# Ending four stage barriers with a GpSimd clear in place of its drain, and clearing the second overflow weight buffer after the first products

## The chip, the cores and the metric

The kernel runs on one Trainium2 chip, as one program on its 8 NeuronCores. Each core works on its own 2048 positions (plus a halo of 130 positions before them) and the cores exchange nothing. The metric is the device time of the slowest core, in microseconds (us), as the median of several executions.

## What is computed

A two-layer decoder trunk over (2, 8192, 1024) float32 with 16 learned positions in front. The reference, cut to its flow:

```python
for layer in range(DEPTH):                       # DEPTH = 2
    if layer < N_A_LAYERS:
        h = h + short_conv_mixer(rms_norm(h, conv_norm_g[i]), ...)
    else:
        k_band, v_band = shared_kv(h, kv_norm_g, w_kv, pos)
        h = h + sliding_window_attention(rms_norm(h, attn_norm_g[j]), ...)
    h = h + hierarchical_moe(rms_norm(h, ffn_norm_g[layer]), ...)
h = rms_norm(h, final_norm_g)
```

The mixture of experts (MoE) picks one of 4 groups for each token and then 2 of its 8 experts. An expert computes `(silu(t @ w_gate[e]) * (t @ w_up[e])) @ w_down[e]`, with 1024 inputs and 256 hidden columns, and the two outputs are added with their weights.

## The kernel before, in words

The program has five phases, written one after the other, and the functions that queue their work are `phase_conv`, `phase_moe(0)`, `phase_stream`, `phase_moe(1)` and `phase_final`. The residual `h` stays in SBUF throughout. Between two phases stands `barrier` (L237 to L249), four times in all.

**The dispatch.** While the convolution phase and the attention phase (`phase_stream`) run, a router on VectorE, GpSimd and TensorE gives every token two slots, and GpSimd scatters the token's row into the DRAM buffer `xs` by indirect DMAs (`scatter`, L136), two for each block of 128 tokens. Each expert has 160 regular slots (128 plus a tail of 32). Tokens beyond 160 go to overflow slots.

**The MoE phase** walks a fixed list `SEQS` of units: 32 "m" units (an expert's 160 regular slots) and 33 (first layer) or 31 (second layer) "o" units (up to 128 overflow rows of one expert). It begins m0, m1, o0, o1, m2, o2, m3, o3. Which expert an "o" unit belongs to is known only at run time, from the table `o_rw` of weight rows and `o_rx` of token rows. `overflow_dve` (L486 to L528) computes both on VectorE, inside the barrier, after VectorE's own signal. An "o" unit past the real overflow has indices out of range, so its gathers move nothing, but its matmuls are still issued.

**Weights.** The "m" units turn over three slots of `arena`; the first three experts are loaded before the phase begins. The "o" units alternate between the fourth slot, `arena[:, 3, :]`, and a buffer of its own, `wov`. Both are cleared by VectorE before the first gather into them, since rows that a gather leaves out must hold finite numbers. `overflow_dve` clears the fourth slot as its last step (L528), as its room held the table's intermediate values; `wov` is cleared at L1078. Each clear adds one to the semaphore `table`. Unit o_j takes the fourth slot when its running number over both layers is even. The first layer has 33 of them, so in the second layer o0 uses `wov` and o1 the fourth slot, the other way round than in the first layer.

**What GpSimd queues at the start of an MoE phase** (`moe_pool`, from L872): five clears of the overflow token buffers `xo` (L877), then, once the table is there, five gathers of overflow tokens, then `load_wo(0)` and `load_wo(1)`, each behind a wait on `table` for its own buffer's clear, and then the loop over units. A later overflow weight gather waits until the unit two before it is done (`down`). Everything on GpSimd's queue goes in program order. So a wait ahead of `load_wo(0)` holds `load_wo(1)` as well.

**What VectorE does there** (`moe_dve`): `XT_dve` copies transposed token rows from PSUM, `GU_dve(k)` multiplies the up product of unit k with the silu of its gate product into `hd` (L1066), `DN_dve` evacuates the down product. TensorE's order is `XT_pe(0)`, `XT_pe(1)`, `GU_pe(0)`, `XT_pe(2)` and then for each k: `GU_pe(k+1)`, `XT_pe(k+3)`, `DN_pe(k)`; L921 is its transposes, L958 the gate and up products, L981 the down products.

**What follows the other two barriers.** `phase_stream` starts with gathers of the MoE results from `ys` (L132) and plain loads of tables and attention weights on GpSimd's queue; the K and V weights (`wk`, `wv`, L910 and L911) are loaded at the very end of `phase_moe(0)`, ahead of the barrier and without a wait for them there. `phase_final` starts with 12 gathers from `ys`.

**The barrier itself.** GpSimd first waits until the phase's DMAs have landed (all scatters into `xs`, or all writes of `ys`). TensorE, ScalarE and VectorE each issue a drain that adds one to `bar` when their earlier work is done. Then GpSimd adds the fourth, and all five queues, SyncE's among them, wait for it. In the listing the name `S("bar")` is that semaphore.

Of the kernel before, what the change touches and what calls it, by code (L numbers as in the profile page):

```python
# [6 lines left out]
F32 = mybir.dt.float32  # L7
# [67 lines left out]
def build_program():  # L75
    nc = bass.Bass("TRN2", target_bir_lowering=False)
# [30 lines left out]
    with ExitStack() as es:  # L107
        made, spare, start = {}, [], {}

        def S(name):  # L110
            if name not in made:
                fresh = name.rstrip("0123456789") in SOFT or not spare
                made[name] = es.enter_context(nc.semaphore(name)) if fresh else spare.pop()
            return made[name]
# [26 lines left out]
        def sb(stack, name, shape, dt):  # L141
            nsb[0] += 1
            return stack.enter_context(nc.sbuf_tensor("sb%d_%s" % (nsb[0], name), list(shape), dt))
# [2 lines left out]
        gains = sb(es, "gains_sb", [128, 6, 8], F32)  # L146
        ident = sb(es, "ident_sb", [128, 128], F32)
        onesb = sb(es, "onesb", [128, 128], BF16)
        epsb = sb(es, "epsb", [128, 1], F32)
        ps = es.enter_context(nc.psum_tensor("psb", [128, 4096], F32))  # L150
        psum = [ps[:, 512 * i:512 * (i + 1)] for i in range(8)]

# [75 lines left out]
        def gm(l, e):  # L228
            return e + NE * l

        def go(l, j):
            return j + NOV[0] * l
# [3 lines left out]
        def barrier(waits, table=None):  # L236


            nbar[0] += 1
            for name, n in waits:  # L240
                pool.wait_ge(S(name), n)
            nc.tensor.drain().then_inc(S("bar"), 1)
            nc.scalar.drain().then_inc(S("bar"), 1)
            nc.vector.drain().then_inc(S("bar"), 1)
            if table is not None:
                overflow_dve(table)
            nc.gpsimd.drain().then_inc(S("bar"), 1)
            for e in (pe, act, dve, pool, sp):
                e.wait_ge(S("bar"), 4 * nbar[0])  # L249

# [320 lines left out]
        def phase_conv():  # L571
            with ExitStack() as st:
# [218 lines left out]
                conv_act()  # L791
                conv_dve()
                barrier([("sc%d" % q, sc_count(q, NKB)) for q in range(2)], 0)
                retire(("jgate", "jval", "gcs", "gbs", "u", "uhalo", "tap0", "tap1", "tap2", "ymul", "xnA"), NS)
                retire(("wo", "hadd"), 4 * NT0)
                retire(("ssA", "lnA", "rsA"), NT0)

        def phase_moe(l):
            with ExitStack() as st:
# [5 lines left out]
                wov = sb(st, "wov", [128, 6144], BF16)  # L805
# [237 lines left out]
                def XT_dve(k):  # L1043
                    kind, i = seq[k]
                    if kind == "o":
                        n = turn_id[("o", l, i)]
                        dve.wait_ge(S("turn"), n + 1)
                        dve.wait_ge(S("up"), unit_o[(l, i - 3)] + 1 if i >= 3 else 0)
                        nc.vector.tensor_copy(out=xU[go(l, i) % 3][:], in_=ps[:, (n % 2) * 512:(n % 2) * 512 + 512].bitcast(BF16).rearrange("p (c x) -> p c x", c=NCH)
                                              ).then_inc(S("xt_dve"), 1)  # L1050
                    elif i % 4 == 0:
                        n = turn_id[("h", l, i // 4)]
                        pv = ps[:, (n % 2) * 512:(n % 2) * 512 + 512].bitcast(BF16).rearrange("p (c x) -> p c x", c=NCH)
                        dve.wait_ge(S("turn"), n + 1)
                        for r in range(4):
                            dve.wait_ge(S("up"), unit_m[(l, i + r - 5)] + 1 if i + r >= 5 else 0)
                            nc.vector.tensor_copy(out=xT[gm(l, i + r) % 5][:, :, 128:CAP], in_=pv[:, :, 32 * r:32 * r + 32]).then_inc(S("xt_dve"), 1)

                def GU_dve(k):
                    kind, i = seq[k]  # L1060
                    G = G0 + k
                    n = CAP if kind == "m" else 128
                    dve.wait_ge(S("up"), G + 1)
                    dve.wait_ge(S("sil"), G + 1)
                    dve.wait_ge(S("down"), G - 1)
                    nc.vector.tensor_tensor(out=hd[G % 2][:, :, 0:n], in0=ps[:, 1536:1536 + 2 * n].rearrange("p (f x) -> p f x", f=2),  # L1066
                                            in1=sil[G % 2][:, :, 0:n], op=ALU.mult).then_inc(S("hd"), 1)

                def DN_dve(k):
                    kind, i = seq[k]  # L1070
                    if kind == "m":
                        g = gm(l, i)
                        dve.wait_ge(S("down128"), g + 1)
                        dve.wait_ge(S("ym%d" % (g % 2)), 16 * (g // 2))
                        nc.vector.tensor_copy(out=ym[g % 2][:], in_=ps[:, 2048:3072]).then_inc(S("ymc"), 1)  # L1075

                def moe_dve():
                    nc.vector.memset(wov[:].bitcast(F32), 0.0).then_inc(S("table"), 1)  # L1078
                    XT_dve(0)
                    XT_dve(1)  # L1080
                    GU_dve(0)
                    XT_dve(2)
                    for k in range(K):
                        if k + 1 < K:
                            GU_dve(k + 1)
                        if k + 3 < K:
                            XT_dve(k + 3)
                        DN_dve(k)
# [3 lines left out]
                moe_pe()  # L1092
                moe_act()
                moe_dve()
                barrier(ys_landed(l))

        def ys_landed(l):
# [4 lines left out]
        def phase_stream():  # L1102
            with ExitStack() as st:
# [459 lines left out]
                stream_act()  # L1563
                stream_dve()
                barrier([("sc%d" % q, sc_count(q, NKB + 16)) for q in range(2)], 1)

        def phase_final():
# [238 lines left out]
```

## Time and profile before

| | us |
|---|---|
| timed executions, median of 3 | 1833.13 |
| lowest and highest of them | 1831.49 and 1843.5 |
| the profiled execution, slowest core (core 2), first to last instruction | 1829.5 |
| the same, fastest core (core 6) | 1795.3 |
| TensorE busy on the slowest core | 1259.1 (69%) |
| GpSimd busy on the slowest core | 685.8 (37%) |

The profile covers one execution. Its own span is 3.6 us under the median of the timed executions; the rest lies before its first and after its last instruction or is scatter between executions. "POOLq" and "SPq" are the sequencers of GpSimd and SyncE, "PE", "DVE", "ACT" and "POOL" the engines TensorE, VectorE, ScalarE and GpSimd. A drain is an instruction of a sequencer and doesn't count as busy time; it shows in the chain of waits, and as what ended another instruction's idle time.

### The profile page before, as it was taken

The numbers are of one execution on the slowest core, as the hardware profiler recorded it, in microseconds if no ns is written. First come the engines' busy times: TensorE is split into PE (matmuls) and PEld (weight loads), VectorE is DVE, ScalarE is ACT, GpSimd is POOL, SyncE is SP. The second block draws the span as 40 slices with busy tenths as digits, with TensorE's granted clock in tenths as the row PEclk, the third lists the DMA queues.
The fourth block names the chain that finished last, engine by engine and source line by source line (L and its number), as shares of the span: only waits on it lengthen the run. The fifth ranks groups of instructions, "written<-read, shape, count | busy, mean of one in ns | idle before, by whom it ended". The sixth has DMA issues, their size and how long they took to land.

```text
span 1829.5 us, 33754 instructions; the slowest of 8 cores (1795.3 to 1829.5 us)
## 1 busy us (share of the span) xinstructions
PE 1259.1 (69%) x11393; PEld 986.2 (54%) x11490; DVE 850.2 (46%) x1947; ACT 744.1 (41%) x1197; POOL 685.8 (37%) x820
## 2 busy tenths in 40 slices
PE   3895799952677687782467867778826878878453
PEld 2784688842565565561244645455625666656342
DVE  1473567655322122221337787787653223223177
ACT  2451354422333232332347775577413333333243
POOL 4010223314322232322477665565234223232277
PEclk9898899975889888986578987899758889999755
DMA  9999886691779698786976653644337799999595
GB/s 167 259 240 114 119 116 105 116 147 67 191 195 238 189 230 223 180 239 158 183 137 137 127 109 85 142 93 93 81 150 198 164 235 256 248 257 226 152 313 198
DMA packets 96140, 314.56 MB, mean 172 GB/s; under 512 B 34727, under 2 KB 45351, under 8 KB 85556
## 3 DMA queue, kind: packets, MB, share of 16 engines
q0 software_dynamic: 55856, 188.56, 55.8%
q1 hardware_dynamic: 40116, 123.84, 19.2%
q8 instruction: 96, 1.57, 0.4%
q14 instruction: 72, 0.59, 0.1%
HBM read 566.13 MB, written 163.58 MB: 399 GB/s over the span
## 4 chain that ended last, share of the span: by engine, by line
PE 36%; DMA 26%; DVE 11%; issue 10%; POOL 9%; ACT 4%; another core or an unknown queue 2%; POOLq 2%; DVEq 1%; ACTq 0%; SPq 0%
DMA sb_wov<-wcat,sb_o_rw 11%; PE psb L958 9%; PE psb L631 6%; DMA sb_arena<-wcat 5%; DMA sb_arena<-wcat,sb_o_rw 5%; PE psb L981 4%; PE psb L1300 4%; PE psb L345 4%; DMA sb_arena<-w_in 2%; PE psb L643 2%; PE psb L921 2%; POOL sb_xq L1214 2%; POOL sb_y L132 2%; PE psb L1351 2%
## 5 line engine op out<-in xcount | busy, mean ns | idle before, releaser
L1066 DVE TENSOR_TENSOR sb_hd<-psb,sb_sil 128x256 bf16<-128x256 f32 (+1 forms) x128 | 58.6, 458 | 492.8 <-PE psb L958 483.0
L631 PE MATMUL psb<-sb_xnA,sb_arena 128*128 128x256 bf16 (+1 forms) x1728 | 205.1, 281 | 22.9 <-DMA sb_arena<-w_in 22.8
L958 PE MATMUL psb<-sb_xT,sb_arena 128*128 128x160 bf16 x2048 | 171.2, 248 | 54.8 <-DMA sb_arena<-wcat 54.0
L958 PEld LDWEIGHTS psb<-sb_xT,sb_arena 128*128 128x128 bf16 x2048 | 158.5, 105 | 80.8 <-issue 80.0
L631 PEld LDWEIGHTS psb<-sb_xnA,sb_arena 128*128 128x128 bf16 x1728 | 171.4, 105 | 46.2 <-issue 24.9
L981 PE MATMUL psb<-sb_arena,sb_hd 128*128 128x512 bf16 (+1 forms) x603 | 157.3, 388 | 3.4 <-issue 1.1
L1024 ACT ACTIVATE sb_yh<-psb 32x1024 f32<-32x1024 f32 x64 | 64.8, 1013 | 179.8 <-PE psb L981 179.8
L1005 ACT ACTIVATE sb_xT<-psb 128x1024 bf16<-128x1024 bf16 x64 | 65.6, 1024 | 144.8 <-PE psb L921 144.8
L1014 ACT ACTIVATE sb_sil<-psb 128x256 f32<-128x256 f32 (+1 forms) x128 | 52.7, 412 | 161.1 <-PE psb L958 160.7
L958 PE MATMUL psb<-sb_xU,sb_wov 128*128 128x128 bf16 x1024 | 74.0, 240 | 63.0 <-DMA sb_wov<-wcat,sb_o_rw 62.9
L132 POOL DMA_INDIRECT sb_xo<-xs,sb_o_rx x64 | 65.9, 1029 | 129.2 <-PE psb L921 115.8
L958 PEld LDWEIGHTS psb<-sb_xU,sb_wov 128*128 128x128 bf16 x1024 | 69.3, 109 | 75.5 <-issue 73.2
L132 POOL DMA_INDIRECT sb_y<-ys,sb_slot x66 | 69.3, 1050 | 67.1 <-PE psb L1361 23.0
L136 POOL DMA_INDIRECT xs<-sb_xr,sb_slot x66 | 72.2, 1094 | 58.4 <-DVE sb_slot L443 38.8
L981 PEld LDWEIGHTS psb<-sb_arena,sb_hd 128*128 128x128 bf16 (+1 forms) x640 | 55.2, 100 | 70.5 <-issue 35.1
L755 DVE TENSOR_TENSOR sb_u<-psb,sb_gcs 128x256 f32<-128x256 f32 (+1 forms) x72 | 29.4, 408 | 135.5 <-PE psb L631 78.3
L958 PE MATMUL psb<-sb_xU,sb_arena 128*128 128x128 bf16 x1024 | 69.0, 231 | 33.4 <-DMA sb_arena<-wcat,sb_o_rw 33.4
L136 POOL DMA_INDIRECT ys<-sb_yo,sb_o_rx x64 | 64.9, 1014 | 70.1 <-ACT sb_yo L1028 45.2
L132 POOL DMA_INDIRECT sb_arena<-wcat,sb_o_rw x32 | 32.1, 1004 | 153.3 <-PE psb L981 151.1
L132 POOL DMA_INDIRECT sb_wov<-wcat,sb_o_rw x32 | 32.1, 1005 | 152.8 <-PE psb L981 150.3
L1075 DVE COPY sb_ym<-psb 128x1024 f32<-128x1024 f32 x64 | 78.4, 1224 | 22.9 <-PE psb L981 22.8
L958 PEld LDWEIGHTS psb<-sb_xU,sb_arena 128*128 128x128 bf16 x1024 | 65.5, 104 | 43.0 <-issue 37.9
(208 smaller groups left out, 2877.4 us busy)
## 6 DMA issues: line engine op xcount, KB each, us to landing
wb<-wcat POOLq DMA_DIRECT2D x33, 1536.0 KB, 16.5
sb_arena<-wb SPq DMA_DIRECT2D x33, 1536.0 KB, 13.6
sb_arena<-wcat POOLq DMA_DIRECT2D x31, 1536.0 KB, 14.4
ys<-sb_ym SPq DMA_DIRECT2D x64, 512.0 KB, 9.3
sb_xg<-xs SPq DMA_DIRECT2D x64, 256.0 KB
xs<-sb_zrow POOLq DMA_DIRECT2D x1, 10240.0 KB, 114.3
sb_h<-xT POOLq DMA_DIRECT2D x8, 1024.0 KB, 63.6
ys<-sb_yh SPq DMA_DIRECT2D x64, 128.0 KB
```

The lines of the kernel that those rows point to most:

```text
L132: return nc.gpsimd.indirect_dma_start(out=out, out_offset=None, in_=src, in_offset=bass.IndirectOffsetOnAxis(ap=idx, axis=0), bounds_check ...
L136: return nc.gpsimd.indirect_dma_start(out=dst, out_offset=bass.IndirectOffsetOnAxis(ap=idx, axis=0), in_=src, in_offset=None, bounds_check ...
L345: mm = nc.tensor.matmul(ps[:, 3584 + 64 * b:3584 + 64 * b + 36], lhsT=B["x32"][:, c, 128 * b:128 * b + 128], rhs=B["wr"][:, c, :], start=( ...
L631: mm = nc.tensor.matmul(ph(bank, half, n), lhsT=wcol(j, c, part), rhs=xn[ti % 2][:, c, :n], start=(c == 0), stop=(c == NCH - 1))
L958: mm = nc.tensor.matmul(ps[:, bank * 512 + f * n:bank * 512 + (f + 1) * n], lhsT=w_[:, col:col + 128], rhs=x_[:, c, 0:n], start=(c == 0), ...
L981: mm = nc.tensor.matmul(ps[0:b - a, (bank + half) * 512:(bank + half + 1) * 512], lhsT=hd[G % 2][:, f, a:b], rhs=w_[:, col:col + 512], sta ...
L1005: nc.scalar.activation(out=xT[gm(l, i) % 5][:, :, 0:128], in_=ps[:, (n % 2) * 512:(n % 2) * 512 + 512].bitcast(BF16).rearrange("p (c x) -> ...
L1014: nc.scalar.activation(out=sil[G % 2][:, :, 0:n], in_=ps[:, 1024:1024 + 2 * n].rearrange("p (f x) -> p f x", f=2), func=AF.Silu).then_inc( ...
L1024: nc.scalar.activation(out=yh[g % 2][:], in_=ps[0:T2, 3072:4096], func=AF.Copy).then_inc(S("y67"), 1)
L1066: nc.vector.tensor_tensor(out=hd[G % 2][:, :, 0:n], in0=ps[:, 1536:1536 + 2 * n].rearrange("p (f x) -> p f x", f=2), in1=sil[G % 2][:, :, ...
L1075: nc.vector.tensor_copy(out=ym[g % 2][:], in_=ps[:, 2048:3072]).then_inc(S("ymc"), 1)
L1300: mm = nc.tensor.matmul(ph(4, half, n), lhsT=w3[:, c, col + half * 128:col + half * 128 + 128], rhs=x_[:, c, :n], start=(c == 0), stop=(c ...
```

## The change

GpSimd's drain in the barrier becomes a clear of one float32 column, whose completion adds the fourth count to `bar`. The column is a second one of `epsb`, the constant that the root mean squares use; it is written by nobody else after the start and read by nobody. GpSimd's waits for the landed DMAs stand ahead of it as before. And VectorE's clear of `wov` moves from the front of `moe_dve` to behind `GU_dve(0)`, the first unit's product with its silu.

```diff
-        epsb = sb(es, "epsb", [128, 1], F32)
+        epsb = sb(es, "epsb", [128, 2], F32)
+        mark = epsb[:, 1:2]
...
-            nc.gpsimd.drain().then_inc(S("bar"), 1)
+            nc.gpsimd.memset(mark[:], 0.0).then_inc(S("bar"), 1)
...
                 def moe_dve():
-                    nc.vector.memset(wov[:].bitcast(F32), 0.0).then_inc(S("table"), 1)
                     XT_dve(0)
                     XT_dve(1)
                     GU_dve(0)
+                    nc.vector.memset(wov[:].bitcast(F32), 0.0).then_inc(S("table"), 1)
                     XT_dve(2)
```

VectorE at the start of the first MoE phase, in the kernel before; `sb_xT` is the transposed input of the regular units, `sb_xU` that of the overflow units, `sb_hd` the product that the down matmuls read:

```order
L526 CAST sb_o_rw<-sb_arena 128x33 [waits rv]
L528 MEMSET sb_arena 128x3072 [waits table]
L1078 MEMSET sb_wov 128x3072 [waits bar]
L1057 COPY sb_xT<-psb 128x8x32 [waits rsA]
L1057 COPY sb_xT<-psb 128x8x32 x3
L1066 TENSOR_TENSOR sb_hd<-psb,sb_sil 128x320 [waits up,sil]
L1049 COPY sb_xU<-psb 128x1024 [waits rsA]
L1066 TENSOR_TENSOR sb_hd<-psb,sb_sil 128x320 [waits up,sil]
```

The same place in the changed kernel:

```order
L527 CAST sb_o_rw<-sb_arena 128x33 [waits rv]
L529 MEMSET sb_arena 128x3072 [waits table]
L1058 COPY sb_xT<-psb 128x8x32 [waits bar,rsA]
L1058 COPY sb_xT<-psb 128x8x32 x3
L1067 TENSOR_TENSOR sb_hd<-psb,sb_sil 128x320 [waits up,sil]
L1082 MEMSET sb_wov 128x3072
L1050 COPY sb_xU<-psb 128x1024 [waits rsA]
L1067 TENSOR_TENSOR sb_hd<-psb,sb_sil 128x320 [waits up,sil]
```

The clear of `wov` now stands behind the first product into `hd` and ahead of the copy into `xU`, and the wait for the barrier has passed to the first copy into `xT`. The start of the second MoE phase reads alike.

GpSimd at the start of the second MoE phase, before; `sc0` and `sc1` count the landed scatters:

```order
L136 DMA xs<-sb_xr,sb_slot 37888x1024
L877 MEMSET sb_xo 128x512 [waits sc0,sc1,bar]
L877 MEMSET sb_xo 128x512 x4
L132 DMA sb_xo<-xs,sb_o_rx 128x1024 [waits cleared,table]
L132 DMA sb_xo<-xs,sb_o_rx 128x1024 x4
L132 DMA sb_wov<-wcat,sb_o_rw 128x6144 [waits table]
L132 DMA sb_arena<-wcat,sb_o_rw 128x6144
```

The same place in the changed kernel:

```order
L136 DMA xs<-sb_xr,sb_slot 37888x1024
L248 MEMSET sb_epsb 128x1 [waits sc0,sc1]
L878 MEMSET sb_xo 128x512 [waits bar]
L878 MEMSET sb_xo 128x512 x4
L132 DMA sb_xo<-xs,sb_o_rx 128x1024 [waits cleared,table]
L132 DMA sb_xo<-xs,sb_o_rx 128x1024 x4
L132 DMA sb_wov<-wcat,sb_o_rw 128x6144 [waits table]
L132 DMA sb_arena<-wcat,sb_o_rw 128x6144
```

One instruction of GpSimd is new, the small clear of `sb_epsb`. The order of the gathers is the same, and the first weight gather of this phase, into `wov`, waits for the clear that VectorE now issues later.

GpSimd at the end of the first MoE phase and the start of the attention phase, before:

```order
L910 DMA sb_arena<-wk 128x2048 [waits tap1]
L911 DMA sb_arena<-wv 128x2048
L132 DMA sb_y_0<-ys,sb_slot 128x1024 [waits tap2,gbs,u,gcs,yo0,yo1,bar]
L132 DMA sb_y_0<-ys,sb_slot 128x1024
L132 DMA sb_y_1<-ys,sb_slot 128x1024 x2
```

And in the changed kernel:

```order
L911 DMA sb_arena<-wk 128x2048 [waits tap1]
L912 DMA sb_arena<-wv 128x2048
L248 MEMSET sb_epsb 128x1 [waits tap2,gbs,u,gcs,yo0,yo1]
L132 DMA sb_y_0<-ys,sb_slot 128x1024 [waits bar]
L132 DMA sb_y_0<-ys,sb_slot 128x1024
L132 DMA sb_y_1<-ys,sb_slot 128x1024 x2
```

The two weight loads stand ahead of the barrier in both, so what the drain's time covered for them is seen only in the trace.

## Rows read from the trace of the kernel before

**Rows 1.** Spans and granted TensorE clock of cores 2 and 7.

```profile
core 2: 1829.5 us, clock 0.829
...
core 7: 1826.6 us, clock 0.829
```

**Rows 2.** Chain of waits on core 2, three barriers: start us, us, what.

```profile
838.14 7.81 POOLq L247
...
1363.59 8.80 POOLq L247
...
1718.53 8.78 POOLq L247
```

**Rows 3.** GpSimd groups by line: busy us, mean ns of one, idle before.

```profile
L76 POOL MEMSET const-bfloat16-1.0<- 128x1 bf16 x1 | 0.1, 102 | 0.0
```

**Rows 4.** GpSimd in order of time, first barrier: start us, us, instruction, [idle before].

```profile
436.35 0.32 POOL L460 TENSOR_TENSOR sb_r_pick<-sb_r_pos,sb_cst_sb 128x64 f32<-128x64 f32 x1 [5.53 <-DVE sb_cnt L430]
...
455.43 2.45 POOL L877 MEMSET sb_xo<- 128x512 f32 x5 [6.78 <-POOLq L247]
458.75 1.07 POOL L132 DMA_INDIRECT sb_xo<-xs,sb_o_rx  x1 [0.87 <-DVE sb_o_rw L526]
...
465.35 1.00 POOL L132 DMA_INDIRECT sb_arena<-wcat,sb_o_rw  x1 [0.30 <-issue]
466.65 1.00 POOL L132 DMA_INDIRECT sb_wov<-wcat,sb_o_rw  x1 [0.30 <-issue]
```

**Rows 5.** VectorE in order of time, first barrier and first MoE start.

```profile
456.06 0.86 DVE L524 CAST sb_o_rx<-sb_arena 128x33 int32<-128x33 f32 x1
...
470.45 0.49 DVE L1066 TENSOR_TENSOR sb_hd<-psb,sb_sil 128x320 bf16<-128x320 f32 x1 [5.21 <-ACT sb_sil L1014]
```

**Rows 6.** TensorE in order of time, units o0 and o1 of the first MoE phase.

```profile
477.72 2.41 PE L958 MATMUL psb<-sb_xU,sb_arena 128*128 128x128 bf16 x32 [2.58 <-DMA sb_arena<-wcat,sb_o_rw]
...
483.53 1.96 PE L958 MATMUL psb<-sb_xU,sb_wov 128*128 128x128 bf16 x32
```

**Rows 7.** Stretches of core 2 after the second barrier's wait: engines, PEclk, DMA share, GB/s.

```profile
842.00:844.00 2.00, 0.00 (x0) 0.00 (x0) 0.00 (x0) 0.00 (x0) 0.00 (x0) 0.50 0.78 156
844.00:848.00 4.00, 0.00 (x0) 0.00 (x0) 0.00 (x0) 0.00 (x0) 1.06 (x1) 0.50 0.07 2
848.00:852.00 4.00, 0.00 (x0) 0.00 (x0) 0.00 (x0) 0.00 (x0) 3.24 (x4) 0.50 0.66 154
```

**Rows 8.** VectorE in order of time, third barrier and second MoE start.

```profile
1368.89 0.18 DVE L524 CAST sb_o_rx<-sb_arena 128x31 int32<-128x31 f32 x1
...
1373.68 2.62 DVE L1078 MEMSET sb_wov<- 128x3072 f32 x1 [0.59 <-issue]
1377.70 0.89 DVE L1057 COPY sb_xT<-psb 128x256 bf16<-128x256 bf16 x4 [1.40 <-PE psb L921]
1383.26 0.49 DVE L1066 TENSOR_TENSOR sb_hd<-psb,sb_sil 128x320 bf16<-128x320 f32 x1 [4.68 <-ACT sb_sil L1014]
```

**Rows 9.** GpSimd and TensorE on core 2, o0 of the second MoE phase.

```profile
1382.40 0.99 POOL L132 DMA_INDIRECT sb_wov<-wcat,sb_o_rw  x1 [0.30 <-issue]
...
1387.82 1.96 PE L958 MATMUL psb<-sb_xU,sb_wov 128*128 128x128 bf16 x32
```

**Rows 10.** Core 1, unit o2 of the second MoE phase: its gather, its matmuls.

```profile
1387.10 1.00 POOL L132 DMA_INDIRECT sb_wov<-wcat,sb_o_rw  x1 [0.27 <-issue]
...
1391.89 2.63 PE L958 MATMUL psb<-sb_xU,sb_wov 128*128 128x128 bf16 x32 [2.44 <-DMA sb_wov<-wcat,sb_o_rw]
```

**Rows 11.** Core 7, second MoE start: m0's product, o0's gather and matmuls.

```profile
1378.44 0.49 DVE L1066 TENSOR_TENSOR sb_hd<-psb,sb_sil 128x320 bf16<-128x320 f32 x1 [10.67 <-ACT sb_sil L1014]
...
1372.68 0.99 POOL L132 DMA_INDIRECT sb_wov<-wcat,sb_o_rw  x1 [0.27 <-issue]
...
1386.91 1.95 PE L958 MATMUL psb<-sb_xU,sb_wov 128*128 128x128 bf16 x32 [2.01 <-DMA sb_wov<-wcat,sb_o_rw]
```

## The prediction, before the changed kernel had run

> **What bounds the kernel now.** I read the spans of the cores first, then the chain of waits around each barrier, then GpSimd, VectorE and TensorE in order of time around the same places, and last the DMA share in short stretches. Core 2 sets the time, with 1829.5 us from first to last instruction; core 7 is 2.9 us shorter [rows 1]. No clock is odd on either. The sum below is for core 2's own profiled execution. The median of the timed ones, 1833.13, is 3.6 us above that span, and I carry the sum over to it.
>
> The reader is to see GpSimd's drain itself on the chain, at three of the four barriers, with 7.81, 8.80 and 8.78 us [rows 2]. It starts only when the DMAs that GpSimd waits for have landed, and all five queues wait for it; meanwhile only VectorE's table goes on, where there is one. At the first barrier it is not on core 2's chain. There GpSimd stood idle for 6.78 us up to its clears of `xo`, most of it for landing scatters and drain, but the next thing, the token gather at 458.75, was released by VectorE's table [rows 4]. So the four barriers have different limits, and each is a case of its own: B1 (convolution to first MoE), B2 (first MoE to attention), B3 (attention to second MoE), B4 (second MoE to final norm).
>
> **What the clear costs in the drain's place.** The trace has clears of a 128x1 column on GpSimd, 102 ns each [rows 3]. Does GpSimd owe the drain's time to something that the next instruction would pay? At 436.35 a vector operation of GpSimd starts 0.15 us after VectorE's release, and its idle time of 5.53 us is all that lies between it and the scatters issued before it [rows 4]. It is not held up after their issue. So I take the clear at 0.1 us (bounds: 0.1 and the whole drain).
>
> **B4.** On the chain with 8.78 us, and no transfer is under way beside it, since all writes of `ys` have landed by then; the gathers of the final phase start straight behind. 8.78 less 0.1 is 8.7. What is late next is the same chain of gathers, only earlier. Bounds: 8.0 and 8.8. I take **-8.7**.
>
> **B2.** On the chain with 7.81 us. But here the drain covers work: the two loads of K and V weights were issued just ahead of it, and the DMA engines are still busy with them at 842 to 844. After that they idle until the gathers behind the barrier fill them. From 842 to 844 the busy share is 0.78, to 848 it is 0.07, to 852 it is 0.66 [rows 7]; 0.78 x 2 + 0.07 x 4 + 0.66 x 4 is 4.5 us of work in ten, and 5.5 us idle. Issued 7.7 us earlier, gathers and tables run behind `wk` and `wv` on the same DMA engines, and what can be won is the idle part. Least is the stretch that is almost empty (844 to 848, 4 us), most the whole drain less 0.1. I take the row that shows the work, **-5.5**. The Trainium skill speaks to the same point ("DMA: Bandwidth & Descriptors", section "Issuing engines are not separate DMA queues"): transfers started from any engine end up on the same 16 DMA engines and interleave there. By that rule an earlier issue wins only idle DMA time, so -5.5; by the chain of waits alone B2 would give -7.7. The trace agrees with the rule as far as the shares above go.
>
> **B1.** Two things move. VectorE's clear of `wov` (2.62 us, [rows 8]) leaves its place ahead of the first copy into `xT`, so m0 and m1 come about 2.6 us earlier. That wins nothing if o0's weights aren't there: TensorE starts o0 at 477.72, after 2.58 us of waiting for the gather issued at 465.35 [rows 4, 6]. That gather stands behind the token gathers, and these start when the table is there, as before. The table itself gets a little earlier: VectorE's cast of 128x33 took 0.86 us while GpSimd cleared `xo` beside it, and the like of it in the second layer, with no clear beside it, 0.18 [rows 4, 5, 8]. With the drain gone the clears run some microseconds earlier (6.78 us at most, [rows 4]), beside other instructions of the table, and 0.7 us come back. I take **-0.7**. The Trainium skill has a rule for it ("SBUF — State Buffer", section "Who interferes with whom"): casts and copies in VectorE's two-port modes and GpSimd's instructions lock each other out, while a vector instruction with two SBUF inputs is held only by a GpSimd instruction that reads SBUF. By the rule the clears cost nothing at their new place; if they did block there as at 456.06, the sum would lose the 0.7 again. That the cast was held agrees with the rule.
>
> The other thing is the gather into `wov` for o1. It waits for the clear, which now follows the first product. That product ended at 470.94 [rows 5]; less 2.62 and 0.7 it is 467.6, plus 2.6 for the clear 470.2, plus 0.9 until GpSimd issues (as between table and token gather, [rows 4]): 471.1, against 466.65 before [rows 4], 4.4 us later. TensorE wants o1 at about 482.8 (483.53 less 0.7) and did not wait for it before [rows 6], so there are 11.7 us for the landing. Two landings bound it: 4.8 us (issued at 1387.10, used after a wait at 1391.89, [rows 10]) and 14.2 (1372.68 to 1386.91, [rows 11]). The first leaves room, the second costs 2.5. Bounds of B1: -3.3 (m0's start passes on in full) and +2.5. Behind the waiting gather stand only further token gathers on GpSimd, which wait for TensorE's transposes anyway.
>
> **B3.** The drain's 8.80 us [rows 2] are worth little, as VectorE's table is late next. The first copy into `xT` can start at 1373.7, where the clear of `wov` starts now, behind the table; it starts at 1377.70 [rows 8], held until then by TensorE, whose input SyncE loads only behind the barrier. So m0 is 4.0 us earlier. But in this phase `wov` belongs to o0, so the first weight gather of all waits for the moved clear, and the other one behind it. The product ends at 1383.75 [rows 8]; less 4.0 it is 1379.75, plus 2.62 for the clear and 0.9 to the issue: 1383.2, against 1382.40 [rows 9], 0.8 later. With the short landing of 4.8 us o0 starts at 1388.0; before it started at 1387.82 [rows 9]. That is +0.2, and TensorE waits where before it had work. All later gathers hang on o0's end. On a core whose o0 has real overflow rows it is worse: core 7 took 14.2 us from issue to use and waited already, and there the product ended only at 1378.93 [rows 11]. Less 2.62 for the clear that goes from its front, plus 2.62 for the clear behind it, plus 0.9, its gather would be issued at 1379.8 against 1372.68. Bounds: -4.0 (o0's gather lands while m0 and m1 run) and +7.1 (core 7). I take **+0.2**, core 2's own.
>
> **The sum.** -0.7 - 5.5 + 0.2 - 8.7 = -14.7. The span becomes 1814.8, the median 1833.1 - 14.7 = **1818.4 us**. All low bounds together give -3.3 - 7.7 - 4.0 - 8.8 = -23.8 (1809), all high ones +2.5 - 4.0 + 7.1 - 8.0 = -2.4 (1831).
>
> **The rivals.**
> A, every barrier pays in full what it can: the stream's start follows its chain and not the DMA engines, m0's head start carries through both MoE phases. For it: the drain is on the chain at B2, and later DMA waits there are soft. Against: the shares of [rows 7]. It gives 1809 to 1812.
> B, the change doesn't do what it says: the drain's time is GpSimd finishing something, and the clear or the next gather pays it. For it: 8.80 and 8.78 are strangely equal, and nothing in the trace says what the drain waits for. Against: the row at 436.35. It gives 1833, plus or minus 2.
> C, the late weight gather turns the sign. Place: o0 and o1 of both MoE phases, on a core with real overflow there, as core 7. Price: the issue later by 7.1 us in the second phase as above, and about the same in the first (there too the product comes late on such a core), and each landing longer by up to 5 us because the expert loads that m0's end releases now run beside it: 24 in all, against 14 won at B2 and B4. Core 7 would end at 1826.6 + 10 = 1837, and the median at 1840, slower than before. It decides from 14 us lost on one core. For it: gathers of 14 us exist. Against: the delay is paid once per phase, and later waits for DMA can absorb it.
> D, the same on a smaller scale, 4 to 9 us lost at B3: 1822 to 1828.
>
> **How the numbers follow.** The forecast 0.54 (own range 1813 to 1822.5), A 0.22, B 0.06, C 0.05, D 0.13. The range 1809 to 1828 holds the forecast, nearly all of A and D. A measurement of this kernel tells about 1% from no change, here 18.3 us, so 1814.8 is the border to faster: all of A and a sixth of the forecast, 0.31. Slower by over 1% would need more than C's price: 0.02. The rest, 0.67, lies within 1%.
>
> **What would show each step.** In the chain of waits of the changed kernel no GpSimd drain, and the clear of `epsb` with about 0.1 us within 0.2 of the landing at all four barriers (against B). At B4 the first gather some 0.9 us behind the last landing. At B2 no empty stretch of DMA, and the mask's landing 5 to 6 us nearer to the end of the MoE phase; 7 or more speaks for A. At B1 the 128x33 cast at about 0.2 us, `wov`'s gather some 4 us later against the first token gather, o0 waiting for its weights as now. At B3 TensorE is idle ahead of o0, waiting for the gather into `wov`, as it was not before on core 2. I am wrong if o0 starts 3 us earlier against the end of the attention phase, or if a core's o-units are shifted by more than 5 us.

## The result and the profile after

The changed kernel took 1820.38 us (median of 20; 1812.02 to 1848.86), the kernel before, beside it on the same chips, 1833.94 (median of 20). The ratio is 0.9933, with an interval of 0.9912 to 0.9955. That is 12.3 us of 1834 (8.3 to 16.1), and less than 1%. Here and below the medians are of all executions, while a ratio sets only those in the faster of the chip's two states against each other, so the two can differ a little. The profiled execution spans 1815.0 us.

Spans of cores 2 and 7, after, to set against [rows 1]:

```profile
core 2: 1811.1 us, clock 0.829
...
core 7: 1815.0 us, clock 0.830
```

Core 2 won 18.4 us, core 7 only 11.6, and so the core that sets the time in this execution is core 7. The span of the slowest core fell by 14.5.

Chain of waits on core 2 around the second and fourth barriers, after (start us, us, what), to set against [rows 2]:

```profile
828.56 2.37 DMA ys<-sb_yh
...
831.16 0.11 POOL sb_epsb L248
...
832.03 1.05 POOL sb_y L132
...
839.11 11.82 DMA sb_mask<-mask
...
1706.70 2.33 DMA ys<-sb_yh
...
1709.27 0.11 POOL sb_epsb L248
...
1710.15 1.03 POOL sb_y L132
```

The clear of one column stands 0.23 us behind the landing of the last write of `ys` (828.56 plus 2.37 is 830.93), takes 0.11, and the first gather is issued 0.76 us behind it. There is no drain of GpSimd left, and what stood in its place before, 7.81 and 8.78 us, is gone from GpSimd's queue.

GpSimd at the first barrier, core 2, after, to set against [rows 4]:

```profile
449.51 0.10 POOL L248 MEMSET sb_epsb<- 128x1 f32 x1 [1.93 <-DMA xs<-sb_xr,sb_slot]
449.72 2.37 POOL L878 MEMSET sb_xo<- 128x512 f32 x5
456.62 1.07 POOL L132 DMA_INDIRECT sb_xo<-xs,sb_o_rx  x1 [4.53 <-DVE sb_o_rw L527]
```

The clears of `xo` take 2.37 us; nothing is charged to them. GpSimd then stands idle for 4.53 us until VectorE's table is there. So at B1 on core 2 the table ends last, before and after. On the other cores the clears of `xo` ended some 0.4 us behind the table in the kernel before.

VectorE and GpSimd at the third barrier, core 2, after, to set against [rows 8, 9]:

```profile
1368.72 0.81 DVE L1058 COPY sb_xT<-psb 128x256 bf16<-128x256 bf16 x4
1374.87 0.49 DVE L1067 TENSOR_TENSOR sb_hd<-psb,sb_sil 128x320 bf16<-128x320 f32 x1 [5.33 <-ACT sb_sil L1015]
1375.95 2.62 DVE L1082 MEMSET sb_wov<- 128x3072 f32 x1 [0.59 <-issue]
```

```profile
1371.70 1.00 POOL L132 DMA_INDIRECT sb_xo<-xs,sb_o_rx  x1 [0.30 <-issue]
1379.35 0.99 POOL L132 DMA_INDIRECT sb_wov<-wcat,sb_o_rw  x1 [6.66 <-DVE sb_wov L1082]
```

GpSimd has issued its token gathers at 1372.70 and then waits 6.66 us for the moved clear. TensorE on core 2 waits 2.36 us for the gather. On core 7 it waits longer. Core 2, then core 7:

```profile
1381.85 1.95 PE L959 MATMUL psb<-sb_xU,sb_wov 128*128 128x128 bf16 x32 [2.36 <-DMA sb_wov<-wcat,sb_o_rw]
```

```profile
1384.28 3.57 PE L959 MATMUL psb<-sb_xU,sb_wov 128*128 128x128 bf16 x32 [12.96 <-DMA sb_wov<-wcat,sb_o_rw]
```

On core 7 that is 12.96 us of idle TensorE, against 2.01 in [rows 11].

Stretches of core 2 behind the second barrier, after (columns as in [rows 7]):

```profile
832.00:836.00 4.00, 0.00 (x0) 0.00 (x0) 0.00 (x0) 0.00 (x0) 3.06 (x3) 0.50 1.04 149
836.00:840.00 4.00, 0.00 (x0) 0.00 (x0) 0.00 (x0) 0.00 (x0) 4.00 (x7) 0.50 0.87 176
840.00:844.00 4.00, 0.00 (x0) 0.00 (x0) 0.00 (x0) 0.00 (x0) 1.86 (x4) 0.50 0.88 280
```

The DMA share, the number ahead of the last, is 0.87 and more: there is no empty stretch. Before, one of 4 us stood at 0.07.

**Between anchors.** For all cores I measured stretches between fixed anchors in each profiled execution. "Slots" is the end of VectorE's last slot write ahead of an MoE phase, "end" the end of that phase's last down matmul. Means over the 8 cores in us; in order the kernel before, the changed kernel, and the signal alone, without the moved clear (e1):

| stretch | before | changed | signal alone |
|---|---|---|---|
| B1: slots to first copy into `xT` | 22.3 | 18.4 | 21.6 |
| B1: slots to first weight gather | 23.6 | 22.4 | 22.4 |
| B1: slots to second weight gather (`wov`) | 24.8 | 30.0 | 23.7 |
| B1: slots to o0 | 36.1 | 33.1 | 34.2 |
| B2: end of first MoE phase to tables used (mask landed) | 26.5 | 21.3 | 21.5 |
| B3: slots to first copy into `xT` | 21.6 | 17.9 | 21.1 |
| B3: slots to first weight gather (`wov`) | 27.3 | 28.9 | 22.1 |
| B3: slots to o0 | 36.3 | 34.0 | 32.7 |
| B4: end to first gather | 13.4 | 4.8 | 4.8 |
| B4: end to end of kernel | 113.4 | 104.2 | 104.2 |

A phase's full length scatters by several us from one execution to the next, so the stretches near a barrier carry the argument.

### The profile page after: what moved, and what is told of

Read it like the earlier page. It is cut to its first block, busy times and chain, and to the rows that moved or that the text cites. A ratio compares the mean times of both kernels' runs of the same rounds, so it can differ in the third digit from the quotient of the medians.

```text
span 1815.0 us, 33851 instructions; the slowest of 8 cores (1773.2 to 1815.0 us)
## 1 busy us (share of the span) xinstructions
PE 1269.8 (70%) x11490; PEld 988.2 (54%) x11490; DVE 851.1 (47%) x1947; ACT 744.3 (41%) x1197; POOL 684.2 (38%) x824
## 4 chain that ended last, share of the span: by engine, by line
PE 37%; DMA 25%; DVE 13%; issue 10%; POOL 8%; ACT 4%; another core or an unknown queue 2%; DVEq 1%; POOLq 0%; ACTq 0%; SPq 0%
DMA sb_wov<-wcat,sb_o_rw 11%; PE psb L959 10%; DMA sb_arena<-wcat,sb_o_rw 7%; PE psb L632 6%; PE psb L982 5%; PE psb L1301 3%; PE psb L346 3%; DMA sb_arena<-w_in 2%; PE psb L922 2%; PE psb L644 2%; PE psb L1352 2%; DMA sb_arena<-wcat 2%; POOL sb_y L132 2%; POOL sb_xq L1215 1%
## 5 line engine op out<-in xcount | busy, mean ns | idle before, releaser
L632 PEld LDWEIGHTS psb<-sb_xnA,sb_arena 128*128 128x128 bf16 x1728 | 170.1, 104 | 47.1 <-issue 25.8
L982 PE MATMUL psb<-sb_arena,sb_hd 128*128 128x512 bf16 (+1 forms) x640 | 163.3, 385 | 0.6 <-ACT sb_yo L1029 0.3
L959 PE MATMUL psb<-sb_xU,sb_wov 128*128 128x128 bf16 x1024 | 81.7, 253 | 74.4 <-DMA sb_wov<-wcat,sb_o_rw 74.2
L959 PEld LDWEIGHTS psb<-sb_xU,sb_wov 128*128 128x128 bf16 x1024 | 76.8, 116 | 86.9 <-issue 84.6
## 6 DMA issues: line engine op xcount, KB each, us to landing
ys<-sb_yh SPq DMA_DIRECT2D x64, 128.0 KB, 13.5
```

The source lines that it names most:

```text
L632: mm = nc.tensor.matmul(ph(bank, half, n), lhsT=wcol(j, c, part), rhs=xn[ti % 2][:, c, :n], start=(c == 0), stop=(c == NCH - 1))
L959: mm = nc.tensor.matmul(ps[:, bank * 512 + f * n:bank * 512 + (f + 1) * n], lhsT=w_[:, col:col + 128], rhs=x_[:, c, 0:n], start=(c == 0), ...
L982: mm = nc.tensor.matmul(ps[0:b - a, (bank + half) * 512:(bank + half + 1) * 512], lhsT=hd[G % 2][:, f, a:b], rhs=w_[:, col:col + 512], sta ...
```

## The experiments

Each ratio is to the kernel before on the same chip, with its interval. Line numbers of experiments differ from the listing by a few.

### The two parts alone, and the barriers in pairs

e1_signal_only has the column's clear as signal and leaves `wov`'s clear in front; e2_move_only has the drain and moves `wov`'s clear.

```diff
# e1
-            nc.gpsimd.drain().then_inc(S("bar"), 1)
+            nc.gpsimd.memset(mark[:], 0.0).then_inc(S("bar"), 1)
# e2: drain kept; the moved clear of wov as in the change
```

> The changed kernel with VectorE's clear of wov back in its old place, ahead of the first copy into xT; GpSimd still ends all four barriers with its clear. Theory 1 (the whole gain is the drain's time at B2 and B4, the moved clear is worth nothing): 5 to 6 us won at B2, 9 at B4, about 0.7 at B1, nothing at B3, in all 13 to 15 us under the kernel before, so level with the changed kernel or up to 2 us better than it. Theory 2 (the head start of m0 that the moved clear gives carries through both MoE phases, as the profile of the changed kernel suggests with o0 some 3 us earlier at B1 and 2 at B3): only 8 to 10 us under the kernel before. In the trace both expect the first copy into xT at B1 22 us behind the last write of the slots, as before.

> The kernel before with VectorE's clear of wov moved behind the first product and the four drains kept. Theory 1: no gain at B1, and at B3, where the barrier's end and not VectorE holds m0, the first weight gather is issued about 5 us later than before and o0 starts 1 to 4 us later: 0 to 4 us slower than the kernel before. Theory 2: 2 to 5 us faster, most of it at B1.

Measured: e1 1812.0 us, ratio 0.991 (0.9871 to 0.9948); e2 1830.91, ratio 1.0004 (0.997 to 1.0038). Within these intervals the signal is the whole gain. With the drain kept, the moved clear makes the first copies earlier at B1 (19.1 against 22.3) and o0 too (34.3 against 36.1), but at B3 the gather into `wov` comes at 33.2 instead of 27.3, and o0 at 38.5 instead of 36.3.

e5_clear_b1_b3 and e6_clear_b2_b4 are the changed kernel with the drain put back at the other two barriers.

```diff
-            nc.gpsimd.memset(mark[:], 0.0).then_inc(S("bar"), 1)
+            if nbar[0] in (1, 3):        # e6: in (2, 4)
+                nc.gpsimd.memset(mark[:], 0.0).then_inc(S("bar"), 1)
+            else:
+                nc.gpsimd.drain().then_inc(S("bar"), 1)
```

> The changed kernel, but with GpSimd's drain back at the second and fourth barrier (B2 and B4); clear at B1 and B3, wov cleared late. Theory 1: 0 to 1 us under the kernel before. Theory 2: 4 to 6 us under it, which is what o0 of the two MoE phases gained in the changed kernel's profile (3.0 and 2.3 us as a mean over the cores).

> The changed kernel, but with GpSimd's drain back at the first and third barrier; clear at B2 and B4, wov cleared late. B4 gives 9 us and B2 5 to 6 in either theory; from that goes what the late clear costs beside a drain at B3 (0 to 4 us). Theory 1: 11 to 14 us under the kernel before. Theory 2: 8 to 10 us, since then B1 and B3 hold the rest.

Measured: e5 1828.62, ratio 0.9982 (0.9948 to 1.0017); e6 1829.26, ratio 0.9971 (0.9932 to 1.001). Neither is told from 1 by itself, and the two do not add up to the 0.9933 of the whole except within their intervals. Both theories had asked more of e6, 8 to 14 us; its ratio stands for 5.3 (from 1.8 lost to 12.4 won). The stretches are clearer. e6 has B4 at 105.0 and B2's tables at 22.3, like the changed kernel, and pays at B3 (o0 at 39.9); e5 has B3's o0 at 33.7 and B1's at 33.0, and B2 and B4 as before (26.4 and 113.3). The drain itself is not the same there. Chain of waits on core 2 in e6, third barrier:

```profile
1346.46 10.11 POOLq L251
```

With no drain at B2, the one at B3 takes 10.10 to 10.11 us on every core, against 8.79 to 8.80 in the kernel before, and with none at B3 (e5) the one at B4 takes 8.96 against 8.78. So e6 pays more at B3 than the drain of the kernel before, and its o0 is later than in e2 (38.5). Apart from this, each barrier's part stands by itself.

### Where GpSimd clears `wov`

e3_gpsimd_clears_wov has the signal and gives the clear of `wov` to GpSimd, ahead of those of `xo`. VectorE has no such clear any more, and the counts on `table` are renumbered.

```diff
+                    nc.gpsimd.memset(wov[:].bitcast(F32), 0.0)
...
-                    nc.vector.memset(wov[:].bitcast(F32), 0.0).then_inc(S("table"), 1)
```

> The changed kernel, with wov cleared by GpSimd ahead of its five clears of xo, and no clear of wov on VectorE; the gather into wov waits for nothing but that. From the run with the signal alone and from the changed kernel: the first weight gather of the second MoE phase 22 us behind the last write of the slots (22.1 with the signal alone, 28.6 with the late clear), the first copy into xT at 18 us (21.1 and 17.9). Theory 1 (each of the two halves is worth having and they add): o0 of the second phase at about 29 us where it has no real overflow and at 35 on cores 3 and 7; 17 to 20 us under the kernel before. Theory 2 (GpSimd's clear of 128x3072, some 3 us by the clears of 128x512 with 0.5 us each, holds up VectorE's table beside it, so table and gathers come 2 to 3 us later): level with the signal alone, 14 to 17 us under the kernel before.

Measured: 1821.17, ratio 0.9899 (0.9853 to 0.9945). VectorE in order of time at the first barrier, core 2, the table's step at L519 in e3 and, second, in the changed kernel:

```profile
453.47 0.56 DVE L519 TENSOR_SCALAR sb_arena<-sb_arena 128x33 f32<-128x33 f32 x1
```

```profile
453.23 0.18 DVE L519 TENSOR_SCALAR sb_arena<-sb_arena 128x33 f32<-128x33 f32 x1
```

In e3 GpSimd clears `xo` at that moment, and the step takes 0.56 us for 0.18; and the first weight gather comes at 23.0, against 22.4 in the changed kernel. This agrees with the Trainium skill ("SBUF — State Buffer", section "Who interferes with whom"): a VectorE operation with a scalar can run in a mode that uses both ports, and then it and GpSimd's instruction shut each other out. The copies start at 18.9, nearly as early as in the changed kernel, and at B3 the gather into `wov` at 22.9, nearly as early as with the signal alone, so o0 is at 32.0, the earliest of all up to here.

### What the drain is

e4_two_drains puts a drain and a one-column clear ahead of the kernel's own drain.

```diff
+            nc.gpsimd.drain()
+            nc.gpsimd.memset(mark[:], 0.0)
             nc.gpsimd.drain().then_inc(S("bar"), 1)
```

> The kernel before with GpSimd's drain done twice in each barrier, a one-column clear between the two; only the second signals. Theory 1 (the drain waits for something that GpSimd's earlier indirect DMAs left unfinished, and the small drain at the program's start with 0.17 us is its price without them): the first drain 4.7 to 8.8 us, the second under 0.3 us, the time within 1 us of the kernel before. Theory 2 (a drain costs this much at its place whatever went before it): two drains of 4.7, 7.8, 8.8 and 8.8 us, and some 25 us more in all (7.8 + 8.8 + 8.8 at B2 to B4).

Measured: 1836.78 in one execution, beside 1839.39 for the kernel before. All the instructions of the two drain lines on core 2, with minimum, median and maximum in ns:

```profile
L248 POOLq DRAIN  x4: 4727/8798/10152, 447.6 to 1718.0; - x4
```

```profile
L250 POOLq DRAIN  x4: 165/165/165, 452.4 to 1726.9; - x4
```

The first has the whole time, the second 0.165 us at each barrier. So a drain isn't dear as such. It waits for, or tidies up, something that has piled up since the last one, and e5 and e6 show the same.

e9_clears_before_drain puts 30 one-column clears between the waits and the drain.

```diff
+            for i in range(30):
+                nc.gpsimd.memset(epsb[:, i % 3 + 1:i % 3 + 2], 0.0).then_inc(S("tick"), 1)
+                if i % 3 == 2:
+                    pool.wait_ge(S("tick"), 30 * (nbar[0] - 1) + i + 1)
             nc.gpsimd.drain().then_inc(S("bar"), 1)
```

> The kernel before, with 30 one-column clears on GpSimd (102 ns each in the kernel before, with a wait for themselves after every third) between the last wait of a barrier and its drain, some 4 to 6 us of light work in all. The drain itself stays the kernel's own. Theory 1 (the drain waits for something that GpSimd's DMAs leave under way, and that goes on by itself while GpSimd works): the drain shrinks by about as much as the clears take, at B2 to B4 from 7.8-8.8 us to 3-5, at B1 from 4.7 to under 1.5, and the time stays within 3 us of the kernel before (1834). Theory 2 (the drain itself does a fixed piece of work that begins only with it, owed for each indirect DMA since the last drain): it keeps its 4.7 us at B1 and 7.8 to 8.8 us at B2 to B4, and the time rises by the clears, by 4 to 6 us at each of B2 and B4 and by less at B1 and B3, in all 10 to 20 us.

Measured: 1832.84 in one execution, beside 1828.09 for the kernel before. Chain of waits on core 2 in e9, second and fourth barriers (the first and the last of ten groups of clears, then the drain):

```profile
832.14 0.18 POOL sb_epsb L248 x3
...
834.93 4.90 POOLq L251
...
1709.05 0.18 POOL sb_epsb L248 x3
...
1711.84 8.78 POOLq L251
```

The clears took 2.79 us each time. At B4 the drain stayed at 8.78, as in [rows 2], and B4 as a whole got 2.8 us longer (16.3 against 13.4). The same holds at B1 and B3 on all 8 cores, with 4.73 and 8.79. There Theory 2 holds: a piece of work of fixed size that begins only with the drain. At B2 it shrank from 7.81 to 4.90, by what the clears took (on the 8 cores from 7.8 to 5.1 in the mean), and there Theory 1 holds. B2 is the only barrier with plain loads (`wk`, `wv`) issued on GpSimd just ahead of the drain (V's 1.25 us ahead in the kernel before). V's load in order of time, on core 2, before, and then on core 4 of e2:

```profile
836.89 0.58 POOL L911 DMA_DIRECT2D sb_arena<-wv  x1
```

```profile
832.33 0.58 POOL L911 DMA_DIRECT2D sb_arena<-wv  x1
```

And the same two loads among the DMA issues, where the last number is the time to landing in us:

```profile
sb_arena<-wv POOLq DMA_DIRECT2D x1, 512.0 KB, 7.7
```

```profile
sb_arena<-wv POOLq DMA_DIRECT2D x1, 512.0 KB, 9.5
```

On core 2 it landed at 844.6, and the drain ended at 845.95 [rows 2]. On core 4 of e2 it took 1.8 us longer to land, and the drain took 9.57. In all five kernels that have the loads and a drain at this place (before, e2, e4, e5, e9), on all 8 cores of each, the drain ended 1.35 or 1.36 us behind the landing of V's load, whether it took 4.33 or 10.15 us. So at B2 the drain ends by the landing of a load that no wait of the barrier names, and the clear doesn't wait for it. What the piece of fixed size at the other barriers is, no experiment tells.

### What the K and V loads cover

e7_kv_behind_drain is the kernel before with the loads of `wk` and `wv` moved behind the mask's load, into the attention phase; e8_kv_behind_signal is the same in the changed kernel.

```diff
-                        nc.gpsimd.dma_start(out=flat[:, 16384:18432], in_=wk_d[:]).then_inc(S("wk"), 16)
-                        nc.gpsimd.dma_start(out=flat[:, 18432:20480], in_=wv_d[:]).then_inc(S("wv"), 16)
...
+                    nc.gpsimd.dma_start(out=flat[:, 16384:18432], in_=wk_d[:]).then_inc(S("wk"), 16)
+                    nc.gpsimd.dma_start(out=flat[:, 18432:20480], in_=wv_d[:]).then_inc(S("wv"), 16)
```

> The kernel before, its loads of the K and V weights moved from the end of the first MoE phase to behind the mask's load in the attention phase, behind the barrier. Both theories: in the stretch of the drain at B2 the DMA engines are empty; the mask lands as before, 26 to 27 us behind the last down product.

> The changed kernel with the same move of the loads of the K and V weights to behind the mask's load. Theory 1 (the drain at B2 gave only 5.3 of its 7.6 us because these two loads were still on the DMA engines): now the tables follow the mask 7.5 us earlier than in the kernel before with the same move, at 19 us behind the last down product on all cores. Theory 2 (the other 2 us are lost to something else behind the barrier, as the gathers of y): 5 to 6 us here too. The K and V weights land later by 6 to 10 us, which delays nothing before the first K projection, some 45 us into the phase: the time level with the changed kernel or 1 to 2 us better.

Measured: e7 1853.19 in one execution, beside 1839.39 for the kernel before; e8 1828.03, ratio 0.9941 (0.9905 to 0.9978). In e7 the drain at B2 took 9.28 us on every core, and the tables came at 27.4; in e8 they came at 19.6. So with no transfers beside it, removing the drain brings 7.8 us at this place, and with them 5.2 (26.5 to 21.3). But the two gains are not of the same drain (9.28 against some 7.8 us), and in e8 GpSimd stood idle for 2.83 us ahead of its first gather, where it is 0.76 in the changed kernel, for no reason that the profile shows. The stretch from the first gather to the tables compares better. Its mean over the cores is 14.1 us before and 16.5 in the changed kernel, 13.5 in e7 and 12.8 in e8. It grows only where K and V are still under way, by 2.4 us: work of the DMA engines that the drain had covered, as Theory 1 of e8 had it. That isn't the whole of it, as all 8 cores load K and V, and the stretch grew by 3.5 to 4.8 us on cores 0, 2, 4 and 7, by 2.6 on core 6 and by less than 1 on cores 1, 3 and 5. What makes them differ was not tested. The move itself gains nothing: K and V come later, and the attention phase is 4.6 us longer in e8 than in the changed kernel (520.2 against 515.6).

### The ranking

The last three are the changed kernel, e1 and e3 once more, side by side on one chip.

> The changed kernel once more, beside the next two on one chip. Ratio to the kernel before 0.993 (0.991 to 0.995). Theory 1 (the moved clear of wov is worth nothing, since the late second weight gather takes back at o0 what the earlier copies win): it ties with the signal alone within 0.2%. Theory 2 (the move is a part of the gain): it is faster than the signal alone by 0.2% or more.

> The signal by a cleared column alone, VectorE's clear of wov in its old place. It was measured at ratio 0.991 (0.9871 to 0.9948). Theory 1: 0.991 to 0.993, the same as the changed kernel or a little faster. Theory 2: 0.995 or above.

> The signal by a cleared column, and wov cleared by GpSimd ahead of xo, where GpSimd waits for the table anyway. It was measured at ratio 0.9899 (0.9853 to 0.9945). Theory 1 (early copies and early gathers together are worth 2 to 3 us against the signal alone, since o0 starts 0.7 us earlier at the third barrier and the first copies 2.3 to 2.7 us earlier): 0.989 to 0.991, the fastest of the three. Theory 2 (what follows o0 absorbs it, and VectorE's casts are held by GpSimd's longer clear): a tie with the signal alone, within 0.1%.

Measured: 1815.58, ratio 0.9932 (0.99 to 0.9963); 1815.41, ratio 0.9921 (0.9887 to 0.9955); 1816.23, ratio 0.9931 (0.9904 to 0.9958). The three tie. The earlier figures for e1 and e3, 0.991 and 0.9899, were each a little further from 1; the new ones lie within their intervals. Neither beats the changed kernel by anything that can be told. So Theory 1 of e12 missed: o0 of B3 started at 31.4 there, 1.5 us ahead of the signal alone on the same chip, and nothing of it shows in the time.

The stretch from slots to o0 at B3 is repeated well, though. By core 0 to 7, us (these are my anchors, as in the table above):

```
before              32.2 32.5 32.7 40.2 36.5 39.4 35.1 41.4
changed             32.3 31.9 31.1 42.5 30.9 31.0 30.9 41.6
changed, again      30.9 30.9 31.0 41.4 31.6 31.9 32.2 44.4
signal alone        31.8 31.9 31.9 34.7 31.9 31.9 31.8 35.6
signal alone, again 31.8 31.8 32.7 34.6 31.8 31.9 31.8 36.7
```

Taking the two executions of each together, the moved clear wins 0.2 to 1.3 us on six cores. It costs 6 to 8 us on cores 3 and 7, on which unit o0 has real overflow rows and whose weights therefore really travel.

GpSimd on core 7 with the signal alone, and TensorE there:

```profile
1363.44 1.00 POOL L132 DMA_INDIRECT sb_wov<-wcat,sb_o_rw  x1 [0.27 <-issue]
```

```profile
1376.98 2.58 PE L959 MATMUL psb<-sb_xU,sb_wov 128*128 128x128 bf16 x32 [3.64 <-DMA sb_wov<-wcat,sb_o_rw]
```

The issue is 13.5 us ahead of the matmuls. In the changed kernel it was at 1371.18 and the matmuls at 1384.28, 13.1 us. The landing takes equally long, and the later issue passes on to o0 in full.

## Why the prediction came out as it did

The time was forecast at 1818.4 and measured at 1820.4, inside the range, and the chance of most weight was on "within 1%". But two of the four terms were wrong, one of them by its mechanism, and both erred the same way, by 2.3 and 2.4 us too little gain in the mean. What hid them lies behind the four barriers: the attention phase kept 3.8 of the 5.2 us of B2, and another core became the slowest.

**Clear at 0.1 us: right.** 0.10 to 0.11 us at all four, 0.2 us behind the landings; the gathers behind it did not wait. Rival B falls. Its argument, that GpSimd has something to finish, was not foolish: e4 and e9 show that the drain does do work of its own. But nobody owes it once there is no drain.

**B4, -8.7: right.** -8.7 to the first gather, and -9.2 to the end of the kernel.

**B2, -5.5: right at its place, wrong in its reach.** The tables came 5.2 us earlier in the mean. Core 2, for which the term was worked out, is not the mean: it won 3.5 at the tables, cores 1, 3 and 5 some 7. The rule on which the term was built held in the mean: transfers behind the signal share the DMA engines with K and V. The Trainium skill says the same ("DMA: Bandwidth & Descriptors", section "Issuing engines are not separate DMA queues"), and the 2.4 us by which the stretch from the first gather to the tables grew agree with it. Why three cores paid next to nothing is open. What the prediction had not seen is that the drain itself ended by the landing of V's load, 1.35 us behind it. Of the 5.2, the whole attention phase kept 3.8 in the mean, and on core 2 none in this execution (520.7 to 523.5). The term was passed on at full value to the end, with only the low bound for what a longer phase can give back.

**B1, -0.7: mis-sized, -3.0 in the mean (core 2: -1.8).** The step "these start when the table is there, as before ... 0.7 us come back" was too small for the first weight gather, which came 1.1 us earlier. The cast of 128x33 did come down to 0.18 us and the table 0.6 us forward in the mean, but on seven cores the gathers had also stood behind the clears of `xo`. And "m0 and m1 come about 2.6 us earlier. That wins nothing" holds only where o0 waits for its weights. On core 5 it started 7.5 us earlier, on core 6 4.0. Signal alone gives -1.9, the moved clear another 1.1. The gather into `wov` came 5.1 us later (4.8 on core 2, 4.4 reckoned), and o1 had room.

**B3, +0.2: its mechanism was half wrong.** -2.2 in the mean, -1.7 on core 2. On core 2, for which it was reckoned, the chain went as drawn up to the issue: m0's product 4.1 us earlier (4.0 reckoned), the gather into `wov` issued 1.2 us later (0.8 reckoned). The term that was mis-sized is the landing, "the short landing of 4.8 us", read from o2 of another core: o0 started 2.5 us behind the issue (1379.35 to 1381.85), and so on all six cores whose gather moves nothing. Another step that failed is "VectorE's table is late next", used to leave the gathers where they were. In the kernel before they did not wait for the table alone. They stood behind the drain and the clears of `xo`, which it held back: these began 17.5 us after the slots, and the table was there at 14.6. With the signal alone the weight gather came 5.1 us earlier (27.3 to 22.1) and o0 3.6. Then the moved clear put it 6.8 us later (28.9), and o0 1.3 in the mean. The first effect I had written off. The line I had drawn myself, "o0 starts 3 us earlier against the end of the attention phase", was crossed on cores 4, 5 and 6, where it started 4.2 to 8.4 us earlier. On these cores another wait went away. ScalarE, core 5, before:

```profile
1377.47 1.28 ACT L1014 ACT_TABLE_LOAD   x1 [6.43 <-remote]
```

And after, the same load of the silu table:

```profile
1349.52 1.28 ACT L1015 ACT_TABLE_LOAD   x1 [1.15 <-PE psb L959]
```

Before, it stood 6.43 us waiting for something that the profile puts outside the core. M0's product ended at 31 to 34 us after the slots on cores 4 to 7, against 28 to 29 on the others. In the changed kernel it ended at 24.5 to 25.8 on all. The wait isn't there in e1 or in e2 either, so each half of the change removes it by itself; why it is there in the kernel before was not tested.

**Rival C, the late gather on a core with real overflow: its mechanism is real, its price was too high.** On cores 3 and 7 TensorE waited 9 to 11 us longer than with the signal alone, and o0 started 6 to 8 us later. But there the signal had won about as much, so that o0 stood near where it had stood before (41.6 against 41.4 on core 7, 42.5 against 40.2 on core 3). The gather's issue on core 7 came 1.4 us later than in the kernel before, not 7.1, since m0's product there ended 8.9 us earlier. C's price was 24 us; what the late gather cost at o0 was a third of that. Whether it made core 7 the slowest is not shown: in the 20 timed executions of the changed kernel core 4 was the slowest 8 times and core 7 7 times, and core 7 was it in the profiled execution of e12 too, where the gather is early.

**Rival A** would have had 7.7 at B2, and got it in the mean only in e8, without K and V beside the gathers. Cores 1, 3 and 5 of the changed kernel came near it. **D** named the right place and the wrong sign.

**The sum.** -14.7 was forecast on core 2, and core 2 won 18.4; the slowest core's span fell by 14.5 only because core 7 took its place. That the two agree is partly chance. A sum for one core is a sum for the time only while this core stays the slowest.

## What to carry to other kernels

A drain on GpSimd behind indirect DMAs is dear: 4.3 to 10.2 us here. Where it only serves to say that the waited-for transfers have landed, a one-column clear with a semaphore says the same in 0.1 us. It says nothing of transfers that no wait names, as of V's load at B2, for which the drain did stand; such a transfer needs a wait of its own where it is used, as the kernel has for `wk` and `wv`. Before moving a step off one engine's front, look at who stands behind the wait that it satisfies: here the moved clear made the first copies 3.2 us earlier and two weight gathers of B3 6.8 us later, and it was worth nothing that could be told. And work out each term on the core with real work in the unit concerned, since the core that sets the time can change.

## What was not expected of the hardware

The drain's time is the same to 0.01 us on all cores for a given place (4.73 at the first barrier, 8.79 and 8.78 at the third and fourth), and it does not get shorter by waiting 2.8 us first, except behind two plain loads, where it ranged from 7.54 to 7.93 in the kernel before (4.33 to 6.86 in e9) and did shrink. Behind these loads it ended 1.35 or 1.36 us after the second of them had landed, on every core of five kernels. With those loads moved behind it, it was 9.28 on every core, and 8.96 at the third barrier. With no drain at the second barrier, the third took 10.10. A second drain right behind takes 0.165. Something that GpSimd has issued since the last drain seems to set the size; what it is stays open, and so does why the drain without the two loads is longer than most with them.
